# Two transformer blocks in one kernel: attention steps spread over the weight units, the first loads reordered, the last units done per token tile

**Trace summary.** One profiled execution on the slowest core, in us unless ns is written; L12 is line 12 of the kernel. 1 busy time (PEld: TensorE's weight loads), 2 busy tenths in 40 slices (PEclk: granted clock), 3 DMA queues, 4 the chain that ended last, 5 costly groups with the idle time before them and its releaser, 6 DMA issues.

```text
span 2736.8 us, 34678 instructions
## 1 busy us (share of the span) xinstructions
PE 2707.7 (99%) x13940; PEld 2301.3 (84%) x13940; DVE 1682.3 (61%) x2421; ACT 1366.9 (50%) x2032; POOL 0.2 (0%) x4
## 2 busy tenths in 40 slices
PE   8999999999999999999999999999999999999998
PEld 7778888888888888888888888888888888888886
DVE  6666566556655664565555655544568756785675
ACT  6665544344434455445444644444455535553554
POOL 0000000000000000000000000000000000000000
PEclk9999999999999999999999999999999999999999
DMA  6434666666666677668696565544556566656654
GB/s 227 124 100 155 181 190 187 198 184 192 189 196 190 182 184 199 157 150 181 189 194 220 174 184 187 191 146 157 184 178 207 183 207 178 199 183 202 185 185 146
DMA packets 256994, 495.54 MB, mean 181 GB/s; under 512 B 17201, under 2 KB 18481, under 8 KB 256322
## 3 DMA queue, kind: packets, MB, share of 16 engines
q1 hardware_dynamic: 256834, 493.33, 60.9%
HBM read 491.17 MB, written 2.10 MB: 180 GB/s over the span
## 4 chain that ended last, share of the span: by engine, by line
PE 96%; DVE 2%; ACT 1%; DMA 0%; issue 0%; SPq 0%; ACTq 0%
PE ps L446 29%; PE ps L435 16%; PE ps L437 16%; PE ps L436 16%; PE ps L451 15%; PE ps L425 1%; PE ps L517 1%; PE ps L620 1%; PE ps L681 1%; PE ps L662 1%; ACT sS L952 0%; PE ps L537 0%; DMA raw<-in_attn_w_qkv 0%; PE ps L586 0%; DVE wlo L1280 0%; DVE qraw L1402 0%
## 5 line engine op out<-in xcount | busy, mean ns | idle before, releaser
L862 ACT CAST whi<-raw 128x1024 fp32r<-128x1024 f32 x920 | 967.0, 1052 | 1231.6 <-PE ps L437 633.7
L1280 DVE TENSOR_TENSOR wlo<-raw,whi 128x1024 fp32r<-128x1024 f32 x920 | 1121.2, 1221 | 672.9 <-ACT whi L862 671.9
L446 PE MATMUL ps<-XA,whi 128*128 128x512 f32 x1792 | 449.2, 393 | 0.0
L446 PE MATMUL ps<-XC,whi 128*128 128x512 f32 x1664 | 416.9, 393 | 0.0
L435 PE MATMUL ps<-whi,XB 128*128 128x512 f32 x960 | 377.3, 393 | 0.0
L437 PE MATMUL ps<-whi,XB 128*128 128x512 f32 x960 | 374.1, 390 | 0.0
L436 PE MATMUL ps<-wlo,XB 128*128 128x512 f32 x960 | 374.0, 390 | 0.0
L446 PEld LDWEIGHTS ps<-XA,whi 128*128 128x128 f32 x1792 | 322.8, 189 | 57.7
L446 PEld LDWEIGHTS ps<-XC,whi 128*128 128x128 f32 x1664 | 299.7, 189 | 53.5
L435 PE MATMUL ps<-whi,XA 128*128 128x512 f32 x736 | 293.7, 399 | 3.5 <-DVE wlo L1280 3.5
L437 PE MATMUL ps<-whi,XA 128*128 128x512 f32 x736 | 288.0, 391 | 0.0
(11 more groups left out here) (227 smaller groups left out, 1892.0 us busy)
## 6 DMA issues: line engine op xcount, KB each, us to landing
raw<-in_w_up SPq DMA_DIRECT2D x176, 512.0 KB, 3.8
raw<-in_w_in SPq DMA_DIRECT2D x128, 512.0 KB, 4.8
raw<-in_ffn_w_gate SPq DMA_DIRECT2D x88, 512.0 KB, 4.1
raw<-in_ffn_w_up SPq DMA_DIRECT2D x88, 512.0 KB, 4.1
raw<-in_ffn_w_down SPq DMA_DIRECT2D x88, 512.0 KB, 4.3
raw<-in_w_down SPq DMA_DIRECT2D x88, 512.0 KB, 4.2
raw<-in_w_ckv SPq DMA_DIRECT2D x64, 512.0 KB, 3.9
raw<-in_attn_w_qkv SPq DMA_DIRECT2D x40, 512.0 KB, 3.9
```

Of the source, the lines that this page charges most:

```text
L446: pe.matmul(ps[:, b, :], whi[:, i, j, c], both, start=w.begin and j == 0, stop=False)
L862: act.copy(whi[:, u % NSPL, :, :], raw[:, u % NRAW, :, :]).then_inc(s.hi, 1)
L1280: dve.tensor_tensor(wlo[:, u % NSPL, :, :], raw[:, u % NRAW, :, :], whi[:, u % NSPL, :, :].bitcast(F), ALU.subtract).then_inc(s.lo, 1)
```

**Old kernel.**

- median time of 3 runs: 2736.11 us
- profiled execution's own time / its span: 2738.12 us / 2736.8 us
- TensorE matmul busy: 2707.7 us (99%), 13940 instructions
- VectorE busy: 1682.3 us (61%)
- ScalarE busy: 1366.9 us (50%)
- HBM read over the span: 491.17 MB, 180 GB/s
- chain of work that ended last, by engine: PE 96%, DVE 2%, ACT 1%

**Reference program.**

```python
# first block: 32 query heads and 4 key/value heads of 64, window 128, rope, sinks; d_ff 5632
x = x + sliding_window_attention(rms_norm(x, g0), w_qkv, q_norm, k_norm, sinks, w_o)
x = x + swiglu(rms_norm(x, g1), w_gate, w_up, w_down)
# second block
x = x + hybrid_mixer(rms_norm(x, g2), w_in, ..., w_branch, w_out)
x = x + memory_cross_attention(rms_norm(x, g3), rms_norm(mem, g4), w_cq, w_ckv, w_co)
x = x + conv_glu_ffn(rms_norm(x, g5), w_up_2, conv_w, conv_b, w_down_2)
return rms_norm(x, g_final)
```

**Change tried.** Three places are edited.

Attention: in the first three query blocks the last two of the six steps come two units later, so that no step starts at units 25 + 8c and 26 + 8c. The rotation of a query block is done for both token tiles at once, the swap at unit 17 + 8c and the sum at 18 + 8c (before: four pieces, all at unit 16 in block 0, and at 16 + 8c to 19 + 8c in the others); the root is taken one unit earlier; the keys are rotated at unit 10 and transposed at unit 15 instead of 9 and 12.

Beginning: the first 512 columns of x are loaded in two halves, the first ahead of the constants; the loads of x and weights alternate up to weight unit 4; unit 0's split is done in halves; ScalarE and VectorE take halves of `feed` and splits by turns; TensorE runs matmuls on ones before its first work; squares are moved to units 3 to 6.

End: the last four units do all of token tile 0 first and then all of tile 1; each tile is then finished by itself, VectorE and ScalarE scaling two pieces of 512 columns each, and each piece is stored alone (eight stores).

```diff
-FEEDS = {(0, 0): (0, 4), (0, 1): (0, 6), (0, 2): (2, 4), (0, 3): (4, 6),
+FEEDS = {(0, 0): (0, 4), (0, 1): (1, 6), (0, 2): (3, 4), (0, 3): (5, 6),
...
 def attend_slot(n):
-    return 21 + 8 * (n // 6) + n % 6
+    c, i = divmod(n, 6)
+    return 21 + 8 * c + i + (2 if c < 3 and i > 3 else 0)
...
-        sp.dma_start(spk[:, 0:n1], d["pack"][:, 0:n1]).then_inc(s.pack, 16)
-        load_x(0, s.x0)
-        weight(0)
+        for h, sem in ((0, s.x0), (1, s.x0b)):
+            sp.dma_start(x[:, :, h * 256:(h + 1) * 256],
+                         d["x"][:, h * 256:(h + 1) * 256].rearrange("(t p) n -> p t n", p=P)).then_inc(sem, 16)
+            if h == 0:
+                sp.dma_start(spk[:, 0:n1], d["pack"][:, 0:n1]).then_inc(s.pack, 16)
+                weight(0)
+        weight(1)
         load_x(1, s.x1)
-        weight(1)
+        weight(2)
         load_x(2, s.x2)
-        weight(2)
+        weight(3)
         load_x(3, s.x3)
+        weight(4)
...
+        for t in range(2):
+            for h in range(2):
+                sp.wait_ge(s.yd, 2 * t + h + 1)
+                sp.dma_start(d["out"][t * P:(t + 1) * P, final_columns(h)], y[:, t, final_columns(h)]).then_inc(s.out, 16)
+                sp.wait_ge(s.ya, 2 * t + h + 1)
+                sp.dma_start(d["out"][t * P:(t + 1) * P, final_columns(2 + h)],
+                             y[:, t, final_columns(2 + h)]).then_inc(s.out, 16)
...
+        pe.wait_ge(s.ones, 1)
+        warm(8)
...
+            if u > LAST - 4:
+                continue
...
+        for u in range(LAST - 3, LAST + 1):
+            pe.wait_ge(s.lo, u + 1)
+            end = rows_part(u, UNITS[u], 0)
+        end.then_inc(s.end0, 1)
+        for u in range(LAST - 3, LAST + 1):
+            rows_part(u, UNITS[u], 1).then_inc(s.unit, 1)
...
-        q_root_at, q_turn = later(Q, 3), later(Q, 4)
+        q_root_at, q_turn = later(Q, 2), later(Q, 4)
...
-        q_pieces = [{u + (piece if c else 0): c for u, c in Q.items()} for piece in range(4)]
+        q_swap, q_sum = later(Q, 1), later(Q, 2)
...
+                feed(0, 0, 4, (0,))
+                for j in range(2):
+                    dve.wait_ge(s.hi if j else s.hi0, 1)
+                    dve.tensor_tensor(wlo[:, 0, j, :], raw[:, 0, j, :], whi[:, 0, j, :].bitcast(F),
+                                      ALU.subtract).then_inc(s.lo if j else s.lo0, 1)
                 done = 1
-                feed(0, 0, 4)
-            while done <= min(split_until(u) - 1, LAST) or (u >= LAST - 1 and done <= LAST):
+                feed(0, 0, 4, (1,))
+            if u in (1, 3, 5):
+                feed(*FEED[u][0], (0,))
+            while done <= min(split_until(u) - (u != 1), LAST) or (u >= LAST - 1 and done <= LAST):
                 low(done)
                 done += 1
+            if u in (1, 3, 5):
+                feed(*FEED[u][0], (1,))
...
+        for t in range(2):
+            o = x[:, t, final_columns(3)]
+            dve.wait_ge(s.unit if t else s.end0, U_END if t else 1)
+            dve.tensor_tensor(o, ps[:, RES_BANKS[-1] + t, :], o, ALU.add).then_inc(s.rest, 1)
+            last_gain(3, t)
...
+            for h in range(2):
+                o = y[:, t, final_columns(h)]
+                dve.tensor_scalar(o, o, rs[:, t:t + 1], None, ALU.mult).then_inc(s.yd, 1)
```

More of the change, by code:

```diff
@@ L118 @@
 OPERANDS = "AAACAC"
-ROOTS = {0: (5, None), 1: (74, 0), 2: (338, 2), 3: (510, 2), 4: (530, 0), 5: (658, 0)}
+ROOTS = {0: (6, None), 1: (74, 0), 2: (338, 2), 3: (510, 2), 4: (530, 0), 5: (658, 0)}
 RES = [55, 56, 64, 72]
@@ L196 @@
 SEMAPHORES = """raw0 raw1 raw2 raw3 raw4 hi lo unit
-    x0 x1 x2 x3 pack pack2 rows_in pos poolM wpool wa wa2 ba masks mem gf out
+    x0 x0b x1 x2 x3 pack pack2 rows_in pos table0 hi0 lo0 poolM wpool wa wa2 ba masks mem gf out end0 rest
     act dve ones xtr xhi xlo sq rms rrt rs dg wd wide res
@@ L342, in build @@
     ROOT = {u: n for n, (u, _) in ROOTS.items()}
+    SQUARES = {}
+    for (n, c), (u, _) in FEEDS.items():
+        SQUARES.setdefault(u if n else 3 + c, []).append((n, c))
     RESID = {u: i for i, u in enumerate(RES)}
@@ L392, in sync @@
         sp.dma_start(posi[:, :], d["pos"]).then_inc(s.pos, 16)
-        for u in range(3, U_END):
+        for u in range(5, U_END):
             if u == U_IN - 20:
@@ L409, in sync @@
             weight(u)
[L410 to L415, removed]
+        for t in range(2):
[5 more added lines that the diff above has]
+                             y[:, t, final_columns(2 + h)]).then_inc(s.out, 16)
+        sp.wait_ge(s.out, 128)
     def tensor():
@@ L426, in four, with warm, rows_part @@
             t.then_inc(sem, 1)
+        def warm(n):
+            for _ in range(n):
+                pe.matmul(ps[:, 2, 0:P], ones[:, :], ones[:, :], start=True, stop=True)
+        def rows_part(u, w, t):
+            i = u % NSPL
+            for j in range(2):
+                o = ps[:, w.banks[t], :]
+                xh = X[w.x][:, w.xk + j, 0, t * P:(t + 1) * P]
+                xl = X[w.x][:, w.xk + j, 1, t * P:(t + 1) * P]
+                pe.matmul(o, xh, whi[:, i, j, :], start=w.begin and j == 0, stop=False)
+                pe.matmul(o, xh, wlo[:, i, j, :], start=False, stop=False)
+                end = pe.matmul(o, xl, whi[:, i, j, :], start=False, stop=w.end and j == 1)
+            return end
         def rows_unit(u, w):
@@ L431, in rows_unit @@
                 for t in range(2):
+                    if u == 0 and (j, t) == (1, 0):
+                        pe.wait_ge(s.lo, 1)
                     o = ps[:, w.banks[t], :]
@@ L474, in feed @@
             for h in range(2):
+                if (n, c, h) == (0, 0, 1):
+                    warm(6)
+                    pe.wait_ge(s.x0b, 16)
                 four(bank + h, 0, [src[:, t, (4 * c + 2 * h + j) * P:(4 * c + 2 * h + j + 1) * P]
@@ L809, in tensor @@
                 broadcast(wide_at[u])
-            if u == 12:
+            if u == 15:
                 keys()
@@ L846, in tensor @@
                 banks_clear(u, w)
-            pe.wait_ge(s.lo, u + 1)
+            if u > LAST - 4:
+                continue
+            pe.wait_ge(s.lo if u else s.lo0, u + 1)
             if w.kind == "rows":
@@ L862, in high, with feed @@
             act.copy(whi[:, u % NSPL, :, :], raw[:, u % NRAW, :, :]).then_inc(s.hi, 1)
-        def feed(n, c, bank):
+        def feed(n, c, bank, halves=(0, 1)):
             o = X[OPERANDS[n]]
-            for h in range(2):
+            for h in halves:
                 act.wait_ge(s.xtr, 2 * FEED_AT[n, c] + h + 1)
@@ L879, in squares @@
                     act.wait_ge(s.sq, 2 * FEED_AT[n, c] + t)
+                else:
+                    act.wait_ge(s.table0, 1)
                 act.activation(junk[:, :], src[:, t, c * 512:(c + 1) * 512], ACT.Square,
@@ L1141, in cross_values, with last_squares @@
                 e.then_inc(s.oxh, 1)
-        def last_squares(c):
+        def last_squares(c, t):
             ss = stat(6)[0]
[L1147 to L1155, removed]
+            if c < 3:
+                act.wait_ge(s.res, len(RES) - 3 + c)
+            else:
+                act.wait_ge(s.rest, t + 1)
+            if c or t:
+                act.wait_ge(s.fsq, 2 * c + t)
+            else:
+                act.wait_ge(s.sq, 2 * len(FEEDS))
+            act.activation(junk[:, :], x[:, t, c * 512:(c + 1) * 512], ACT.Square,
+                           accum_out=ss[:, t * 4 + c:t * 4 + c + 1]).then_inc(s.fsq, 1)
+            if (c, t) == (2, 1):
                 act.activation(stat(6)[1][:, 0:1], stat(5)[2][:, 0:1], ACT.Sqrt)
-        q_root_at, q_turn = later(Q, 3), later(Q, 4)
+        q_root_at, q_turn = later(Q, 2), later(Q, 4)
         p_turn, p_values = later(ATTEND, 2), later(ATTEND, 3)
@@ L1162, in scalar @@
         tiles1, tiles2 = later(TILES, 1), later(TILES, 2)
-        high(0)
+        act.wait_ge(s.ones, 1)
+        act.activation(junk[:, 0:1], ones[:, 0:1], ACT.Identity).then_inc(s.table0, 1)
+        act.wait_ge(s.pack, 16)
+        feed(0, 0, 4, (0,))
+        for j in range(2):
+            act.wait_ge(raw_sem[0], 16)
+            act.copy(whi[:, 0, j, :], raw[:, 0, j, :]).then_inc(s.hi0 if j == 0 else s.hi, 1)
         done = 1
@@ L1179, in scalar @@
             for n, c, bank in FEED.get(u, []):
-                if (n, c) != (0, 0):
+                if n:
                     feed(n, c, bank)
-            for n, c, bank in FEED.get(u, []):
+            for n, c in SQUARES.get(u, []):
                 squares(n, c)
@@ L1262, in scalar @@
                 memory_rows(u, (u - U_CV) // 8 - 1)
[L1263 to L1270, removed]
+            if u in RES[-4:-1]:
+                for t in range(2):
+                    last_squares(RES.index(u) - len(RES) + 4, t)
+        for t in range(2):
+            last_squares(3, t)
+            ms, rs = stat(6)[1][:, t:t + 1], stat(6)[2][:, t:t + 1]
+            act.wait_ge(s.fms, t + 1)
+            act.activation(ms, ms, ACT.Sqrt).then_inc(s.frt, 1)
```

(87 more changed lines are left out.)

**Outcome.** The edit saved 0.6% of the run time.

The changed kernel takes 2720.93 us (median of 5, 2719.54 to 2721.19) against 2736.24 us (median of 5, 2734.66 to 2737.73): 15.3 us less, a ratio of 0.994 with a 95% interval of 0.9929 to 0.9951. The forecast was 2721 us.

What follows compares the result with a forecast made beforehand. TensorE, busy for 99% of the span, was taken to set the time, so only its gaps could be won: 9.5 + 2.5 + 2.9 = 14.9 us, giving 2721 us, 8 times in 10 between 2714 and 2728.

Steps and rivals of the forecast that it cites:

- Attention: Query blocks' attention steps: earlier, merged rotation and two free units close TensorE's gaps and low clock, 9.5 us of some 13.
- Beginning: Start of the kernel: halved loads, splits by turns and a warmed engine start the second unit about 2.5 us earlier than 15.02.
- End: After the last residual add, 11.4 us: one token tile left behind the last matmul and half-size stores save some 2.9 us.
- two stretches of 25 us: Behind the attention's gaps: a granted clock averaging 0.93 in two stretches, worth about 1.75 us each.
- six steps on end: Attention steps following one another beside the query transposes; packed at units 27 to 32 they might saturate VectorE and ScalarE.
- a way to no gain: Saturated VectorE and ScalarE move the gaps, half-by-half splitting delays first weights; only the end is won, 2733 us.
- The sum: Whole kernel: attention 9.5, beginning 2.5 and end 2.9 us make 14.9 us saved, so 2721 us.

**Why the prediction was right, and which of its terms were wrong.**

The main cause of the 15.3 us is that VectorE finishes rotating a block of queries before TensorE comes to transpose it. With the whole attention part put back alone, the kernel took 2735.19 us against 2720.93, 14.3 us more. The rotation's place makes most of that: with the rotation put back alone it took 2742.21 us, with the attention steps' slots put back alone 2723.78 us, and with the rotation at its new units but in as many instructions as before 2721.50 us. So with the steps at their old slots the rotation, together with the root and the keys, is worth 2735.19 - 2723.78 = 11.4 us; the root and the keys were not put back by themselves. The edits are not independent: spread steps with the old rotation (2742.21 us) are worse than steps, rotation, root and keys all at their old units (2735.19 us), since the moved steps come to lie on the old rotation's last unit, and TensorE then waits 3.45 us in place of 1.94 for each of three blocks.

The mechanism is one of order. VectorE works through one list: in each unit a weight's low half, a step's maxima, and, once ScalarE has the exponents, the probabilities; whatever stands behind these in the list waits with them. Before, VectorE's last rotation sum in the second block ran here:

```profile
107.32 0.76 DVE L1391 TENSOR_TENSOR qtmp<-qraw,ropeBq 128x256 f32<-128x256 f32 x2
...
109.45 0.69 DVE L1400 TENSOR_TENSOR qraw<-qraw,ropeAq 128x512 f32<-128x512 f32 x1
110.18 0.69 DVE L1402 TENSOR_TENSOR qraw<-qraw,qtmp 128x512 f32<-128x512 f32 x1
...
110.92 1.09 PE L425 MATMUL ps<-spk,qraw 128*128 128x128 f32 x8 [1.94 <-DVE qraw L1402]
```

It ended at 110.87 us, and TensorE, idle for 1.94 us, began the transposes at 110.92. The trace shows no wait of VectorE from 98.20 us, where the rotation's first piece began, to that end: it worked all the while, and between the four pieces stood two steps' maxima and probabilities and three low halves. In the changed kernel:

```profile
99.12 1.22 DVE L1466 TENSOR_TENSOR qraw<-qraw,ropeAq 128x1024 f32<-128x1024 f32 x1
100.37 1.23 DVE L1468 TENSOR_TENSOR qraw<-qraw,qtmp 128x1024 f32<-128x1024 f32 x1
...
103.77 1.03 PE L438 MATMUL ps<-spk,qraw 128*128 128x128 f32 x8
```

The sum ends at 101.60 us, 2.2 us ahead of transposes that begin at 103.77 and wait for nothing.

The steps of the prediction:

- Attention, counted at 9.5 us of about 13 to be had. Right mechanism, too small. By the medians it is 14.3 us with the new beginning and 12.7 us with the old one (2736.24 - 2718.99 = 17.3 us from the kernel before to the changed kernel with the old beginning, less 4.5 for the end; 13.3 by the runs of the kernel before that were made beside it, 2736.80 us). Between the profiles it is 14.2 us. There idle time fell from 9.6 to 0.9 us, 8.7 us, and the other 5.5 us are close to the low clock that went with the pauses. The prediction counted two stretches of 25 us at a granted clock of 0.93, 1.75 us each. The kernel before has a third, the first line here, while behind its wait of 1.94 us at 110.92 us, the second line, the clock stayed at 1.00 (columns: length, busy time per engine, granted clock, DMA share, GB/s):

```profile
185.00:210.00 25.00, 22.55 (x121) 17.60 (x120) 15.77 (x43) 15.46 (x35) 0.00 (x0) 0.93 0.30 96
105.00:130.00 25.00, 22.68 (x131) 18.03 (x132) 17.05 (x46) 16.76 (x40) 0.00 (x0) 1.00 0.36 106
```

  So about 14.9 us were to be had in that execution. The prediction discounted the gain for fear that six steps on end beside the transposes would saturate VectorE and ScalarE; in the changed kernel no wait for the later blocks' queries is left.
- Beginning, counted at 2.5 us won. This step failed: the new beginning loses 1.9 us (with the old one put back the kernel took 2718.99 us). The prediction had named the cause as a way to no gain, splitting by halves that delays the first weights, but not put it into the sum. The first unit does start earlier, 8.50 us against 10.34. But the low half of the second unit, whose high half was ready at 10.56 us, stood on VectorE behind half a split of x that needs TensorE's next transposes, and ran at 13.65; TensorE waited 2.63 us and started that unit at 15.01 us, as before. In four of five profiles with this beginning and this wait the clock then fell (to 0.76, in one to 0.55, granted from 15 to 22 us), and the later units came 1.5 us or more behind. With that one low half moved ahead, the unit started at 12.32 us and the kernel took 2718.50 us. Even so that is only 0.5 us below the old beginning, no more than the kernel before differs between the two sets of runs (2736.29 and 2736.80 us): of the 2.7 us by which the unit started earlier, 1.6 were left at unit 15, and ScalarE now waited 2.9 us for weight loads in place of 0.8. The 2.5 us were not to be had with this arrangement.
- End, counted at 2.9 us. It is 4.5 us, from 11.44 to 6.89. The halved add and squares and the shorter issuing were right, 3.0 us together; missed was the time that the bytes take after the last issue. The issues of the kernel before (count, KB each, median us to landing) and then of the changed one, from the last stretch of the trace:

```profile
out<-y SPq DMA_DIRECT2D x4, 512.0 KB, 4.0
```

```profile
out<-y SPq DMA_DIRECT2D x8, 256.0 KB, 2.5
```

  Before, 2.1 MB left at 373 to 387 GB/s behind the last matmul, 5.5 us; now one half of it leaves under the second tile's matmuls and 2.8 us remain. The time from the last issue's end to the end of the span went from 3.87 to 2.28 us, the 1.6 us that the sum lacked. The Trainium skill's page "DMA: Bandwidth & Descriptors", section "Bandwidth", gives about 358 GB/s for a core when both cores of an HBM domain stream, and 425 GB/s measured for a load of 16 MB with the other core idle. These stores, one core alone, ran at 373 to 387 GB/s, above the first figure, so here the measured rate is the one to reckon with.
- The sum, 2721 us, came out to 0.1 us by luck. Put in one after the other, attention, end and beginning are worth 12.7, 4.5 and -1.9 us, the 15.3 us measured. Against these the prediction had 3.2 us too little for the attention and 1.6 us too little for the end, and 4.4 us too much for the beginning. The attention part is worth 1.0 to 1.6 us more beside the new beginning (14.3 us) than beside the old one (12.7 to 13.3 us). About 1.3 us shows in the profile with the attention part alone put back: there TensorE waited for the keys and for a low half around the key transposes at unit 12, and needed 1.85 us from one weight matmul to the next, where the kernel before needed 0.58. The changed kernel transposes the keys three units later and does not wait there.

The low clock stood behind three of the four long pauses in the attention of the kernel before, at a matmul start every 0.43 us, against every 0.23 us otherwise. This agrees with the Trainium skill's "TensorE: Matmul & The Clock Gate", Part 1, by which the half clock is the default state and work on the engine releases it: 1.2 against 2.4 GHz. Why the fourth pause left the clock at 1.00 stays open.

**What to carry to other kernels.**

When engines walk one list of stages, a producer's place in the list can be worth more than its length: put work that a busy engine consumes at least a full stage ahead, and not behind an instruction that waits for a third engine. Moving only the neighbours can make it worse (2742.21 us here), so test the edits apart. A wait on the limiting engine costs more than its length where the clock falls behind it, and before a transfer made earlier is counted as a gain, its operand has to be followed through the order of every engine that handles it.

**What was not expected of the hardware.**

The same wait of about 2.6 us at 12 to 15 us brought the clock down to 0.76 or 0.55 in four profiles and left it at 1.00 in another, so that one and the same beginning took 55.2 us or 56.7 and more to unit 15. With the new beginning the clock was up in time for the first unit: its matmuls start every 0.23 us from the second on, where the old beginning, put back, shows several starts 0.43 us apart. The matmuls on ones were not taken out by themselves, so their share in this is not shown; and the pause that follows can take it back.
